# Decoder trunk on eight cores: the last half's output projection and last second MLP matmuls taken by token block, over five weight slots

**Profiler page.** The page is one execution under the profiler, slowest core; times in us unless marked ns, Lnnn a source line. Parts: engine busy times, 40 slices in busy tenths (PEclk is TensorE's granted clock), DMA queues, the critical chain, the costliest instruction groups (busy, mean ns, idle before and its releaser), DMA issues.

```text
span 4220.3 us, 67447 instructions; the slowest of 8 cores (4217.5 to 4220.3 us)
## 1 busy us (share of the span) xinstructions
PE 4117.7 (98%) x21608; PEld 2005.6 (48%) x21608; DVE 2577.2 (61%) x4489; ACT 1530.9 (36%) x2448; POOL 353.1 (8%) x671
## 2 busy tenths in 40 slices
PE   5899999999999999999999999999999999999998
PEld 2445444454444544445444454444544455444443
DVE  5766666656666566556666566655666565665645
ACT  4633333333333333333333333333344333433312
POOL 0000000100001000000000000000000000000000
PEclk9999999999999999999999999999999999999999
DMA  8544555445554455444554455544555445545544
GB/s 168 97 82 78 98 96 89 77 77 96 99 87 76 79 102 99 83 79 77 99 98 81 75 88 97 101 76 78 86 98 97 74 77 92 97 84 88 97 76 94
DMA packets 105313, 378.62 MB, mean 90 GB/s; under 512 B 11792, under 2 KB 12432, under 8 KB 104976
## 3 DMA queue, kind: packets, MB, share of 16 engines
q0 software_dynamic: 96048, 356.07, 50.0%
q1 hardware_dynamic: 8928, 18.25, 1.4%
HBM read 721.91 MB, written 8.39 MB: 173 GB/s over the span
## 4 chain that ended last, share of the span: by engine, by line
PE 95%; DVE 2%; issue 1%; ACT 1%; DMA 0%; DVEq 0%; ACTq 0%; POOL 0%; SPq 0%; POOLq 0%
PE bank L730 26%; PE bank L612 26%; PE bank L741 21%; PE bank L659 15%; PE bank L636 5%; PE bank L688 0%; PE bank L703 0%; DMA WmT<-wsgT 0%; PE bank L700 0%; PE bank L666 0%; PE bank L672 0%; PE bank L651 0%; ACT sqb L780 0%; PE bank L707 0%; DVE hb L983 0%
## 5 line engine op out<-in xcount | busy, mean ns | idle before, releaser
L730 PE MATMUL bank<-aT,wB 128*128 128x512 bf16 x5120 | 1139.1, 379 | 0.0
L741 PE MATMUL bank<-hb,wB 128*128 128x512 bf16 x4096 | 919.8, 380 | 3.5 <-DVE hb L983 2.9
L730 PEld LDWEIGHTS bank<-aT,wB 128*128 128x128 bf16 x5120 | 494.7, 98 | 571.9
L612 PE MATMUL bank<-hb,wB 128*128 128x512 bf16 x3072 | 694.4, 379 | 4.3 <-ACT big L891 3.1
L1155 DVE TENSOR_TENSOR xT_sb<-bank,xT_sb 128x512 f32<-128x512 f32 x640 | 429.9, 687 | 367.1 <-PE bank L730 364.4
L659 PE MATMUL bank<-hb,wA 128*128 128x512 bf16 x2808 | 632.4, 381 | 3.1 <-DVE hb L976 2.5
L741 PEld LDWEIGHTS bank<-hb,wB 128*128 128x128 bf16 x4096 | 396.3, 98 | 461.7 <-issue 9.6
L901 ACT ACTIVATE rlb<-bank 128x512 f32<-128x512 f32 x512 | 304.4, 596 | 698.1 <-PE bank L741 688.7
L1164 DVE TENSOR_TENSOR aT<-rlb 128x512 bf16<-128x512 f32 x512 | 345.4, 689 | 314.7 <-ACT rlb L901 314.3
L1177 POOL DMA_DIRECT2D wB<-wst x480 | 253.3, 528 | 2889.2 <-PE bank L730 1087.2
L1144 DVE TENSOR_TENSOR big<-bank,big 128x512 f32<-128x512 f32 x384 | 264.5, 689 | 361.7 <-PE bank L612 334.6
(11 more groups left out here) (132 smaller groups left out, 2963.2 us busy)
## 6 DMA issues: line engine op xcount, KB each, us to landing
wB<-wst POOLq DMA_DIRECT2D x288, 512.0 KB, 5.9
wA<-wst POOLq DMA_DIRECT2D x117, 768.0 KB, 7.7
wB<-wst POOLq DMA_DIRECT2D x192, 384.0 KB, 4.7
wA<-wst POOLq DMA_DIRECT2D x51, 512.0 KB, 6.1
aT<-wst POOLq DMA_DIRECT2D x11, 768.0 KB, 8.3
yT<-big SPq DMA_DIRECT2D x32, 256.0 KB, 2.7
xT_sb<-xT SPq DMA_DIRECT2D x16, 256.0 KB, 9.2
xT_sb<-xT SPq DMA_DIRECT2D x8, 512.0 KB, 8.7
```

The source lines that it names most:

```text
L612: ins = pe.matmul(out=b[:, :], lhsT=w[:, kc, c0:c0 + 128], rhs=rhs[:, kc, tsl(tb)], start=(kc == 0), stop=(kc == nk - 1))
L730: ins = pe.matmul(out=b[:, :], lhsT=w[:, kc, (oc % 2) * 128:(oc % 2 + 1) * 128], rhs=aT[:, kc, tsl(tb)], start=(kc == 0), stop=(kc == 7))
L741: ins = pe.matmul(out=b[:, :], lhsT=w[:, kc, j * 128:(j + 1) * 128], rhs=hb[H % 2][:, kc, tsl(tb)], start=(kc == 0), stop=(kc == 7))
```

**Timings so far.**

| what | before |
|---|---|
| time, median of 3 runs (lowest to highest) | 4250.18 us (4248.26 to 4261.15) |
| the profiled execution's own time | 4222.31 us |
| its span, slowest core | 4220.3 us |
| TensorE matmul busy | 4117.7 us (98%) |
| VectorE busy | 2577.2 us (61%) |
| ScalarE busy | 1530.9 us (36%) |
| TensorE's share of the chain that ended last | 95% |
| mean granted clock of the cores | 0.991 to 0.992 |

**Reference program.**

```python
D_MODEL, BATCH, SEQ, DEPTH, D_FF = 1024, 8, 2048, 4, 4096
for l in range(DEPTH):
    h = rms_norm(x, g_mix[l])
    ...                                    # three token mixers, gates -> merged
    x = x + merged @ w_o[l]
    h2 = rms_norm(x, g_ffn[l])
    x = x + jnp.square(jax.nn.relu(h2 @ w_ff1[l])) @ w_ff2[l]
return rms_norm(x, g_final)
```

**Change tried.** For H = 7 the tokens of wo go through all eight output-channel groups for token block 0 and then for block 1, each followed by its square; the first block's norm (n2mm, n2rs, n2h) stands within the second pass, the second block's behind it. The first two groups of f1 are then taken block by block. The last f2 (q = 3) and the final norm's tokens (fsq, fmm, frs, fout) go the same way. The weight blocks of the last half's wo, f1 and f2 take turns over five slots (A0, A1, B0, B1, B2). The row counter r of f1 follows the new order.

```diff
+def _last_wo(H):
+
+    out = []
+    for oc in range(8):
+        out += [("wo", H, oc, 0), ("n2sq", H, oc, 0)]
+    for oc in range(8):
+        out += [("wo", H, oc, 1), ("n2sq", H, oc, 1)]
+        if oc == 1:
+            out += [("n2mm", H, 0), ("n2rs", H, 0)]
+        if oc >= 3:
+            out += [("n2h", H, kc, 0) for kc in ((0, 1), (2, 3), (4, 5), (6,), (7,))[oc - 3]]
+    out += [("n2mm", H, 1), ("n2rs", H, 1)] + [("n2h", H, kc, 1) for kc in range(8)]
+    return out + [("f1", H, 0, i, tb) for tb in range(NTB) for i in range(2)]
+
+
+def _last_f2(H):
+
+    out = []
+    for oc in range(8):
+        out += [("f2", H, NQ - 1, oc, 0), ("fsq", 1, oc, 0)]
+    for oc in range(8):
+        out += [("f2", H, NQ - 1, oc, 1), ("fsq", 1, oc, 1)]
+        if oc == 1:
+            out += [("fmm", 1, 0), ("frs", 1, 0)]
+        if oc >= 3:
+            out += [("fout", 1, kc, 0) for kc in ((0, 1), (2, 3), (4, 5), (6,), (7,))[oc - 3]]
+    return out + [("fmm", 1, 1), ("frs", 1, 1)] + [("fout", 1, kc, 1) for kc in range(8)]
...
     for H in range(NH):
         G = H + 1
         out += _gw_phase(H)
-        front = sum(_sg_tokens(G), []) if G < NH else []
+        if G == NH:
+            out += _last_wo(H)
+            for u in _ffn_units(H)[4:-8]:
+                out += u
+            out += _last_f2(H)
+            break
+        front = sum(_sg_tokens(G), [])
...
-    out += _both("fmm", 1) + _both("frs", 1) + [("fout", 1, kc, tb) for kc in range(8) for tb in range(NTB)]
...
     slots = {"I": ["A0", "X0", "A1", "X1"], "A": ["A0", "A1"], "B": ["B%d" % i for i in range(POOLS["B"][0])]}
+    slots["L"] = slots["A"] + slots["B"]
...
-                p = "I" if p == "A" and b[0] == 0 else p
+                if p == "A" and b[0] == 0:
+                    p = "I"
+                elif p == "B" and b[0] == NH - 1 and b[1][0] != "gw":
+                    p = "L"
...
-                        r = 16 * q + 4 * i + 2 * tb + j
+                        r = BASE["v_a", t] - 64 * H + j
```

More of the change, by code:

```diff
@@ L163, in _ffn_units @@
         for oc in range(8):
[L164 to L167, removed]
-    return out
+            out.append(_both("f2", H, q, oc))
+    return out
+def _last_wo(H):
[21 more added lines that the diff above has]
+    return out + [("fmm", 1, 1), ("frs", 1, 1)] + [("fout", 1, kc, 1) for kc in range(8)]
 def _order():
@@ L197, in _order @@
             out += units.pop(0)
[L198 to L205, removed]
+        out += _both("sgln", G)
+        out += units.pop(0)
+        for t in _mixers(G):
+            if t == ".":
+                out += units.pop(0) if units else []
+            else:
+                out.append(t)
         for u in units:
             out += u
-    out += _both("fmm", 1) + _both("frs", 1) + [("fout", 1, kc, tb) for kc in range(8) for tb in range(NTB)]
     assert len(set(out)) == len(out)
```

**Outcome.** New time over old: 1.0022, so close to no change.

| what | before | changed |
|---|---|---|
| time, median of 18 runs each | 4251.94 us | 4260.22 us |
| median of the 11 and 13 undisturbed runs | 4248.97 us | 4259.96 us |
| ratio of the undisturbed runs to before, 95% interval | | 1.0022, 1.0013 to 1.0031 |
| the profiled execution's own time | 4222.31 us | 4260.59 us |
| span of core 7 in it | 4220.3 us | 4229.5 us |

What follows compares the result with a forecast made beforehand. TensorE was taken to bound the half where the change acts, with VectorE's serial order setting the changed time. Plus 6.5 us before the MLP and plus 4.8 us at the end, 11.3 us on 4250.18, gave 4261.5 us (4251 to 4270).

Steps and rivals of the forecast that it cites:

- the first term: Between output projection and MLP: a later MLP start and a partly low clock cost plus 6.5 us.
- the second: At the kernel's end: last accumulation about 10.5 us later, 6 us taken back by eight scalings, plus 4.8 us.
- Each chain becomes serial on VectorE: Both reordered stages: residual add, ScalarE square, accumulation, next add in series, 2.25 us against TensorE's 1.74 us.
- VectorE falls about 4 us behind in the first pass: First pass by token block: VectorE ends it about 4 us behind TensorE.
- The first block's eight scalings stand inside the same serial order of the second pass: Second pass: first block's norm on ScalarE and eight scalings at 0.67 us join the serial order; last accumulation ends near 3983.5.
- TensorE idles some 11 us: Before the MLP: second norm multiply stands ahead of its first chain, so TensorE idles some 11 us.
- The low clock behind that wait: MLP start after some 11 us idle: runs partly at the low clock, about 2.5 us more.
- the start: MLP start after the output projection: near 3984, where today's start is worth 3980 at full rate.
- The end costs 4.8 us: Kernel's end: last accumulation about 10.5 us later; eight of sixteen scalings no longer follow, taking back 6 us.
- The five slots give nothing: Weight blocks of the last half: no weight wait shows now, so five slots should give nothing.
- The rival: Both stages: square hides, MLP starts about 6 us sooner, tail shrinks about 4 us, 4240 us; no separate chance given.

**Why the prediction was right.**

The forecast was 4261.5 us, a loss of 11.3 us, made of 6.5 us between the output projection and the MLP and 4.8 us at the end. Measured were 4251.94 and 4260.22 us by the medians of all runs, a loss of 8.3 us, and 4248.97 and 4259.96 us by those of the undisturbed ones, a loss of 11.0 us, with an interval of 0.13 to 0.31%, which is 5.5 to 13.2 us. In the traces of one core the loss is 5.20 + 5.96 = 11.16 us.

The main cause: by token block (all eight output-channel chains of block 0 in a first pass, those of block 1 in a second), VectorE does residual addition and accumulation of one and the same chain next to each other, and waits 0.95 us for ScalarE's square in between, so that it needs 2.25 us for what TensorE delivers every 1.73 us. With each square moved one chain later, and nothing else changed, the kernel took 4218.55 us beside 4223.07 us of the kernel before on the same chip: the loss became a gain of 4.5 us.

The mechanism was foreseen, step by step; that the sum came out so close is in part luck, since the first term was 1.3 us too large and the second 1.2 us too small. The second was also added up wrong: 10.5 us later less 6 us taken back is 4.5 us and not 4.8. And the range, from 4251 to 4270 us, reached down to a loss of under 1 us, so that the time alone would not have shown the mechanism.

- Each chain becomes serial on VectorE, 2.25 us a turn. Right: additions of the first pass stand at 3947.78 and 3950.03 us. Before, the other block's operations filled most of this wait: VectorE waited 0.35 us for a square where it now waits 0.95 us. The Trainium skill, page "PSUM — Partial Sum Buffer", section "Engine vs sequencer instructions", says that VectorE's and ScalarE's queues are strictly first in, first out. The trace agrees: late in the first pass VectorE sits idle for 0.95 us ahead of each accumulation, though the next chain's bank is full.
- VectorE falls about 4 us behind in the first pass. Right in kind, and nearer 3 us: the eighth addition starts 14.97 us after the first, and seven chains of TensorE take 12.1 us. The first block's norm multiply, two chains into the second pass, waits 2.22 us for the last accumulation of the first.
- The first block's eight scalings stand inside the same serial order of the second pass and add their own time. Right: with two of them a turn takes 3.56 us, the 0.95 us wait still in it. With the scalings put behind the second pass the kernel stays at 4230.30 us, 7.2 us over before.
- TensorE idles some 11 us, because the second norm multiply stands before the MLP's first chain. Right: 11.19 us of idle time; the MLP starts 3981.53 - 3939.57 = 41.96 us after the output projection's start, 42.5 was forecast.
- The low clock behind that wait costs about 2.5 us more. Too large: the first 16 matmuls behind the wait took 5.38 us where the next 16 took 3.62 us, 1.8 us more; the granted clock is 0.50 from 3981.50 to 3985.00 us. With this the loss up to the second MLP matmuls is 5.20 us, not 6.5: the mis-sized terms are the low clock, by 0.7 us, and the start, by 0.5 us.
- The end costs 4.8 us. Too small, 5.96 us were measured: the last accumulation of the squares ends 41.66 us after the last stage's first matmul, where it was 30.29 us before, so 11.4 us later and not 10.5; eight scalings fewer behind it give back 5.4 us and not 6. The prediction had no low clock here, and there was one: the 32 matmuls behind the first norm multiply of this stage took 8.75 us instead of the 7.07 us of full rate, and VectorE waited 1.21 us for a bank of theirs. In one execution of the kernel with only the end by token block, seven cores took 7.07 us there and lost some 4.3 us at the end, and the eighth took 8.75 us and lost 5.4 us; so about 1 us of the 5.96 us goes with the low clock.
- The five slots give nothing. Right: with the slots alone, and the old order in both places, the three stretches of the last half are 66.17, 165.76 and 46.96 us on an undisturbed core, beside 66.15, 165.76 and 46.86 us before.
- The rival, that the square hides behind other work after all and the time ends near 4240 us, did not come about in this order. Once the squares stand one chain later its direction is right, but its size is not: the first and the last stretch gain 1.7 and 2.2 us on the kernel before, not 6 and 4.

**What to carry to other kernels.**

When a loop over independent blocks is turned inside out, look at what the old order interleaved: here two blocks' chains hid each other's wait between two engines, and the new order made that wait a term of every turn. Compute the turn of the engine that follows the list (with its waits on other engines, not its busy time alone: here 0.95 of 2.25 us were waiting) and compare it with the turn of the engine that bounds; work placed "beside" the bound is only free if it falls into a wait. A shift by one turn in the order of the list can restore the overlap and keep the rest, as it did here.

**What the runs showed of the hardware that was not expected.**

TensorE's granted clock is not the same after equal pauses. In the changed kernel's trace (core 7) a wait of 2.22 us at 3959.22 us is followed by 16 matmuls in 3.61 us, at a granted clock of 1.00, which is the 2.4 GHz level. An equal wait of 2.22 us at 4196.33 us is followed by 32 matmuls in 8.75 us instead of 7.07; the granted clock is 0.53 from 4196.50 to 4200.00 us, mostly the 1.2 GHz level, and 0.99 in the 5.2 us behind that. All eight cores of that execution show both. Cores of one execution can differ, too: with the end alone by token block one core took 8.75 us and seven took 7.07 us after a wait of 2.23 or 2.24 us, and with the scalings behind the pass it was two cores and six. Ahead of both pauses TensorE had been busy without a gap at 1.00; what decides which pause costs something was not found.

Between 200 and 400 us, granted clocks of 0.82 and 0.84 (core 0) and 0.97 and 1.00 (core 7) stand side by side in the same execution of the same program. Core 0 reaches the last half 27.8 us later (3967.40 against 3939.57 us), and the spans, 4257.4 and 4229.5 us, differ by the same.
